# Asking for layer 1's input blocks at pick 96 and splitting two of them between picks 114 and 123

## The chip, the cores and the metric

The kernel runs on all 8 cores of one Trainium2 chip. The cores exchange nothing: each computes 32 of the 256 tokens from start to end, with weights that all of them read from memory, and the host joins the outputs. The metric is device microseconds of the slowest core. A core has a matrix engine (TensorE, PE in the profile), a vector engine (VectorE, DVE), an activation engine (ScalarE, ACT), GpSimd (POOL), and SyncE (SP), which here only issues transfers.

## The reference

Two layers, each an attention mixer and then a mixture of 16384 single-neuron experts, with 256 tokens of width 1024:

```python
for l in range(DEPTH):                       # DEPTH = 2
    h = rmsnorm(x, norm_mix[l])
    if l % 2 == 0:
        x = x + mixer_fox_diff(h, ab_w_in[j], ...)     # layer 0
    else:
        x = x + mixer_swa(h, c_w_in[j], c_sinks[j], c_w_out[j], cos, sin)   # layer 1
    h = rmsnorm(x, norm_ffn[l])
    x = x + peer_ffn(h, peer_w_q[l], peer_sub_keys[l], peer_u[l], peer_v[l])
return rmsnorm(x, norm_final)
```

Layer 1's mixer begins with `proj = h @ w_in`, with `w_in` of 1024 x 1536 (queries 1024 columns, keys 256, values 256). `peer_ffn` picks, for each token and each of 8 heads, 16 experts by the scores of product keys, and sums `gelu(u[e] . h) * weight * v[e]` over the 128 picked experts.

## The kernel before, in words

**Layer 0's experts.** In layer 0 a core works on 128 tokens, one in each partition. A pick is one expert for each of the 128 tokens; there are 128 picks, 16 for each of 8 heads, and heads are routed one after another on DVE (`routed`). For each pick POOL issues one indirect transfer (L558) which fetches 128 rows of 8 KB, `u` and `v` side by side, into one of 7 slots (`SLOTS`). POOL may issue the transfer of pick i when `pick_used` has reached i - 6, that is when TensorE has done with the pick that had the slot before. When the rows have landed, DVE multiplies the `u` half by the token's row and sums it (L1096), ACT takes gelu, weight and a diagonal matrix (L726, L727, L730), and TensorE adds the `v` half, weighted, to two accumulators of 512 columns with four fp32 passes (L1428), which then counts `pick_used` up. After the last pick DVE adds the accumulators to the rows `xo` (L1118, `x_new`).

**Weights.** The projections' weights come in blocks of 1024 x 512 fp32, 2 MB each, into a ring of 3 places, by SP's queue, in the order of `LOAD_ORDER` (`load_block`, L506 and L507). Layer 1 has three input blocks, `("in", 1, 0)` and `("in", 1, 1)` with the queries and `("in", 1, 2)` with keys and values. Their ring places are free once layer 0's query projections of the experts are done, which is ahead of most of the picks. SP waits for `pick_used` ahead of these three loads, by a count of its own, `PICKS[0] - SLOTS + 3` = 124. The next load in the order, `("out", 1, 0)`, waits until `("in", 1, 0)` has been used.

**Splits.** These projections are made of three products of rounded parts: rows and weights are each split into a part `hi` in the reduced fp32 format and the rest `lo`. A block is split in 4 quarters of 128 x 1024: ACT copies a quarter to `w_hi` (L596, `split_hi`), and the rest is made in place by a subtraction, quarter 0 of layer 1's input blocks on POOL (L544) and quarters 1 to 3 on DVE (L894). `w_hi` has two places, so block `("in", 1, 2)` can be split only when block `("in", 1, 0)` has been used. The rows are split in the same way, `h_hi` on ACT (L596) and `h_lo` on DVE (L886).

**Between the layers.** After `x_new` the order on TensorE is: transposes of the new rows (L1233), the two halves of the queries ("q" 0 and 1, each 8 products of `w_hi` with `h_hi`, 8 of `w_hi` with `h_lo`, L1260 and L1267, and then 8 of `w_lo`, L1275), keys, the first half of the values, and the transposes of the queries ("Tq", L1233). On ACT it is: quarters 0 and 1 of block `("in", 1, 0)`, `h_hi`, quarters 2 and 3, squares of the rows, all of block `("in", 1, 1)`, the copy of queries 0, block `("in", 1, 2)`. On DVE: `h_t` (L879), `h_lo`, three quarters of block 0, the inverse root (L849 to L868), three quarters each of blocks 1 and 2, then the rotation of queries and keys. Each engine keeps its written order, so what stands ahead holds up what stands behind.

Layer 1 works on 32 tokens in four copies and has 32 picks.

Of the kernel before, what the change touches and what calls it, by code (L numbers as in the profile page):

```python
# [67 lines left out]
SPLITS = {at: m for m, at in enumerate(SPLIT)}  # L68
HI_RING = 2
QUARTERS = 4  # L70
# [23 lines left out]
SLOTS = 7  # L94
# [4 lines left out]
ROUNDS = [len(heads) for heads in HEADS]  # L99
ROUND_PICKS = [[TOPK // n for n in shares] for shares in SHARES]  # L100
PICKS = [sum(picks) for picks in ROUND_PICKS]
# [5 lines left out]
def index_events(l, r):  # L107

    return sum(ROUNDS[:l]) + l + r


def picks_of(l, r):

    at = sum(ROUND_PICKS[l][:r])
    return slice(at, at + ROUND_PICKS[l][r])
# [20 lines left out]
def split(m, *quarters):  # L136
# [20 lines left out]
           [("pq", 0), ("sc", 0), ("pq", 1), ("sc", 1), ("exp", 0), ("pq", 2), ("pq", 3), ("sc", 2), ("exp", 1), ("pq", 4),  # L157
            ("gate", 0), ("pq", 5), ("add", 0), ("pq", 6), ("exp", 2), ("gate", 1), ("pq", 7), ("add", 1), ("sc", 3),
            ("gate", 2), ("add", 2), ("exp", 3), ("gate", 3), ("add", 3)]]


def picks_in(l, part):
# [98 lines left out]
def trunk(nc, x, consts, masks, scan, gains, w_f, w, keys_t, uv0, uv1, out):  # L261
    uv = [uv0, uv1]
    with ExitStack() as ctx:
# [13 lines left out]
        def sem(name):  # L277
            return ctx.enter_context(nc.semaphore(name))
# [161 lines left out]
        pick_used = sem("pick_used")  # L440
# [7 lines left out]
        def block_place(n):  # L448
            place = PLACE[n]
            return ring[:, place, :] if place < RING else ring_behind[:, place - RING, :]  # L450
# [40 lines left out]
        @block.sync  # L491
        def _(sp):
            sp.dma_start(cf[:], consts).then_inc(consts_in, 16)
            sp.dma_start(xo[:], x[0:P, :]).then_inc(x_in[0], 16)
            sp.dma_start(x_rest, x[P:T, :]).then_inc(x_in[1], 16)

            def load_gain(k):
                place = (k + 1) % 2
                sp.dma_start(gain[:, place, :], gains[k].partition_broadcast(P)).then_inc(gain_in[place], 16)

            def load_block(n):
                if BEFORE[n] is not None:
                    sp.wait_ge(mm_done, LAST_USE[BEFORE[n]] + 1)
                half = C * COLS // 2 if n in HALVED else 0
                if half:
                    sp.dma_start(block_place(n)[:, 0:half], w[n][:, 0:half]).then_inc(w_half, 16)  # L506
                sp.dma_start(block_place(n)[:, half:], w[n][:, half:]).then_inc(w_full[PLACE[n]], 16)  # L507

            for n in range(2):
                load_block(n)  # L510
            sp.dma_start(wf_s, w_f).then_inc(gates_in, 16)
            sp.dma_start(masks_in, masks).then_inc(mixer_in, 16)
            load_block(2)
            sp.dma_start(scan_s, scan).then_inc(scan_in, 16)
            load_gain(0)
            for n in LOAD_ORDER[RING:LATE_BLOCK]:
                load_block(n)
                if n == BLOCK["pq", 0, 0]:

                    assert LAST_USE[BEFORE[n]] == J["in", VF, 1]  # L520
                    sp.dma_start(keys[:], keys_t[0]).then_inc(keys_in, 16)
            sp.wait_ge(pick_used, PICKS[0] - SLOTS + 3)
            for n in LOAD_ORDER[LATE_BLOCK:]:
                if n == BLOCK["pq", 1, 0]:

                    sp.wait_ge(x_new, 2)
                    sp.dma_start(keys[:], keys_t[1]).then_inc(keys_in, 16)
                    load_gain(1)
                load_block(n)
            sp.wait_ge(h_done, 1)  # L530
            load_gain(2)
            sp.wait_ge(y_ready, 1)
            sp.dma_start(out, h_rows[0:OWN, :]).then_inc(stored, 16)
            sp.wait_ge(stored, 16)


        @block.gpsimd
        def _(pool):
            pool.memset(q_pad, 0.0).then_inc(zeroed, 1)
            def split_lo(m):  # L540

                raw, lo, hi = quarter_of(m, POOL_QUARTER[m])
                pool.wait_ge(w_hi_ready, m * QUARTERS + POOL_QUARTER[m] + 1)
                pool.tensor_tensor(lo, raw, hi.bitcast(F32), ALU.subtract).then_inc(w_lo_ready_pool, 1)  # L544

            for m in range(SPLITS["in", 1, 0]):
                split_lo(m)
            for l in range(DEPTH):
                for r in range(ROUNDS[l]):
                    pool.wait_ge(idx_ready, index_events(l, r) + (1 if r == 0 else 2))  # L550
                    for k in range(picks_of(l, r).start, picks_of(l, r).stop):
                        i = first_pick(l) + k
                        if r == 0 and k == ROUND_PICKS[l][0] // 2:
                            pool.wait_ge(idx_ready, index_events(l, r) + 2)
                        if i >= SLOTS:
                            pool.wait_ge(pick_used, i - SLOTS + 1)
                        s = i % SLOTS
                        pool.indirect_dma_start(out=slots[:, s * 2 * D:(s + 1) * 2 * D], out_offset=None, in_=uv[l],  # L558
                                                in_offset=bass.IndirectOffsetOnAxis(ap=idx[:, k:k + 1], axis=0))\
                            .then_inc(slot_full[s], 16)  # L560
                if l == 0:
                    pool.wait_ge(x_new, 2)
                    pool.memset(v_pad, 0.0)
                    split_lo(SPLITS["in", 1, 0])
                    pool.memset(q_own, 0.0).then_inc(zeroed, 1)
                    split_lo(SPLITS["in", 1, 1])
                    pool.memset(pq_t, 0.0)
                    split_lo(SPLITS["in", 1, 2])
                    pool.memset(pq_few, 0.0).then_inc(zeroed, 1)
                    for half in range(2):  # L570
                        split_lo(SPLITS["out", 1, half])

        @block.scalar
        def _(act):
# [144 lines left out]
            def picks_gates(l, r, ks):  # L719

                act.wait_ge(weight_ready, first_round(l) + r + 1)
                spread, width = (ident, P) if l == 0 else (cf[:, CF["copies"]], OWN)
                for k in ks:
                    i = first_pick(l) + k
                    act.wait_ge(dot_done, i + 1)
                    link(act.activation(gates[:, k:k + 1], dots[:, k:k + 1], ACT.Gelu_apprx_tanh))  # L726
                    link(act.activation(gates[:, k:k + 1], gates[:, k:k + 1], ACT.Copy, scale=weight[:, k:k + 1]))  # L727
                    if i >= DIAGS:
                        act.wait_ge(pick_used, i - DIAGS + 1)
                    act.activation(diag[:, i % DIAGS, 0:width], spread, ACT.Copy, scale=gates[:, k:k + 1]).then_inc(diag_ready, 1)  # L730

            def gates_of(l, part):
                for r in range(ROUNDS[l]):
# [42 lines left out]
            def split_some(at, *quarters):  # L776
                for q in quarters:
                    split_hi(SPLITS[at], q)

            split_some(("in", 1, 0), 0, 1)  # L780
            for at in H_SPLIT[2 * TT:]:
                rows_hi(*at)
            split_some(("in", 1, 0), 2, 3)
            all_squares(2, x_rows_new(0))
            split_some(("in", 1, 1), *range(QUARTERS))
            at = RSTD[2, 0]
            for half in range(2):
                bank = bank_of("q", half)[0:OWN, :]
# [40 lines left out]
        def _(dve):  # L829
# [58 lines left out]
            def split_lo(m, q):  # L888

                if q == POOL_QUARTER[m]:  # L890
                    return
                raw, lo, hi = quarter_of(m, q)
                dve.wait_ge(w_hi_ready, m * QUARTERS + q + 1)
                dve.tensor_tensor(lo, raw, hi.bitcast(F32), ALU.subtract).then_inc(w_lo_ready, 1)  # L894
# [194 lines left out]
            def pick_dots(l, ks):  # L1089

                for k in ks:
                    i = first_pick(l) + k
                    dve.wait_ge(slot_full[i % SLOTS], 16 * (i // SLOTS + 1))
                    if k >= 2:
                        dve.wait_ge(dot_done, i - 1)
                    dve.scalar_tensor_tensor(out=product[:, k % 2, :], in0=slot(i)[0], scalar=1.0, in1=h_rows[:], op0=ALU.mult,  # L1096
                                             op1=ALU.mult, accum_out=dots[:, k:k + 1]).then_inc(dot_done, 1)

            def peer(l):
                routed(l, 0)  # L1100
# [63 lines left out]
            def split_some(at, *quarters):  # L1164
                for q in quarters:
                    split_lo(SPLITS[at], q)

            for at in H_SPLIT[2 * TT:]:
                rows_lo(*at)
            split_some(("in", 1, 0), 1, 2, 3)  # L1170
            row_root(2)
            split_some(("in", 1, 1), 1, 2, 3)
            split_some(("in", 1, 2), 1, 2, 3)
            sinks = cf[:, CF["sinks"]]
            mark(dve.tensor_scalar(neg_sink, sinks, -1.0, None, ALU.mult))
# [387 lines left out]
```

## Time and profile before

| what | value |
|---|---|
| runs shown | 745.05, 748.15, 754.64 us (median 748.15) |
| profiled execution, span of the slowest core (core 4) | 736.0 us |
| spans of the eight cores | 725.5 to 736.0 us |
| the runs shown stand above that span by | 9.1, 12.2 and 18.6 us |
| PE, DVE, ACT, POOL busy | 73%, 57%, 38%, 28% of the span |
| bytes moved by core 4 | 218.71 MB, mean 297 GB/s |

The profiled execution's own device time is not listed; its span, from the first to the last instruction of the slowest core, is what the views are read from. Sums of durations are compared with the span, and a difference in the span is carried over to the median of the runs.

### The profile page before, as it was taken

How to read it: one execution, taken by the hardware profiler on the slowest of the kernel's cores; microseconds unless marked ns; L12 is line 12 of the kernel's file. 1: busy time of each engine (PE TensorE's matmuls, PEld its weight loads, DVE VectorE, ACT ScalarE, POOL GpSimd, SP SyncE). 2: the span in 40 equal slices, each digit the busy share in tenths (PEclk: the TensorE clock that was granted, in tenths of full speed). 3: DMA queues.
4: the chain of work that ended last, by engine and by line, in shares of the span. 5: the costliest groups of instructions: out<-in, count | busy, mean ns of one | idle time of the engine just before them, and what ended most of it. 6: DMA issues, size and time to landing. Idle time of an engine off the chain costs nothing.

```text
span 736.0 us, 6353 instructions; the slowest of 8 cores (725.5 to 736.0 us)
## 1 busy us (share of the span) xinstructions
PE 535.0 (73%) x1933; PEld 290.9 (40%) x1933; DVE 416.4 (57%) x1014; ACT 276.4 (38%) x735; POOL 207.0 (28%) x182
## 2 busy tenths in 40 slices
PE   4989999898476496486565764966648899788664
PEld 3768777874132132132221311322213678451110
DVE  5576444853654833835636548444428758976344
ACT  5447553134242322423422424322226731243222
POOL 1221111324233143153232331433204122334420
PEclk9999999999979889799799898999997989999999
DMA  8974245999999999999999999999995859989993
GB/s 263 308 244 160 115 162 163 312 354 303 340 319 339 337 329 337 340 321 341 330 328 344 309 336 344 331 343 340 342 342 191 313 201 323 348 304 321 338 340 131
DMA packets 28017, 218.71 MB, mean 297 GB/s; under 512 B 3120, under 2 KB 3248, under 8 KB 4304
## 3 DMA queue, kind: packets, MB, share of 16 engines
q0 software_dynamic: 23040, 167.78, 67.2%
q1 hardware_dynamic: 4944, 50.53, 20.5%
q8 instruction: 15, 0.25, 0.1%
q14 instruction: 18, 0.15, 0.1%
HBM read 218.17 MB, written 0.13 MB: 297 GB/s over the span
## 4 chain that ended last, share of the span: by engine, by line
DMA 40%; PE 31%; DVE 16%; ACT 6%; issue 6%; POOL 0%; SPq 0%; POOLq 0%; ACTq 0%; DVEq 0%
DMA slots<-uv,route 33%; PE ps_lg L1428 14%; DMA ring<-w 5%; PE ps_mm L1403 3%; DVE w_lo L894 2%; PE ps_mm L1260 2%; PE ps_mm L1267 2%; ACT L726 2%; PE ps_mm L1275 2%; ACT diag L730 1%; PE ps_lg L1352 1%; DVE product L1096 1%; DVE route L1072 1%; ACT gates L727 1%; DVE route L1069 1%
## 5 line engine op out<-in xcount | busy, mean ns | idle before, releaser
L1428 PE MATMUL ps_lg<-slots,diag 128*128 128x512 f32 (+1 forms) x640 | 318.3, 638 | 163.6 <-ACT diag L730 160.8
L1096 DVE SCALAR_TENSOR_TENSOR product<-slots,h_rows 128x1024 bf16<-128x1024 f32 x160 | 194.0, 1225 | 230.4 <-DMA slots<-uv,route 230.2
L558 POOL DMA_INDIRECT slots<-uv,route x160 | 167.9, 1049 | 356.5 <-PE ps_lg L1428 291.0
L1428 PEld LDWEIGHTS ps_lg<-slots,diag 128*128 128x128 f32 (+1 forms) x640 | 109.5, 184 | 368.1 <-ACT diag L730 245.5
L726 ACT ACTIVATE gates<-dots 128x1 f32<-128x1 f32 x160 | 31.9, 199 | 246.6 <-DVE product L1096 246.5
L544 POOL TENSOR_TENSOR w_lo<-ring,w_hi 128x1024 fp32r<-128x1024 f32 x13 | 34.0, 2613 | 118.7 <-ACT w_hi L596 118.7
L894 DVE TENSOR_TENSOR w_lo<-ring,w_hi 128x1024 fp32r<-128x1024 f32 x39 | 53.8, 1423 | 20.4 <-ACT w_hi L596 20.3
L730 ACT ACTIVATE diag<-cf,gates 128x128 f32<-128x128 f32 (+1 forms) x160 | 61.6, 385 | 5.2
L596 ACT ACTIVATE w_hi<-ring 128x1024 fp32r<-128x1024 f32 x52 | 51.8, 1048 | 15.8 <-DMA ring<-w 15.8
L727 ACT ACTIVATE gates<-gates,route 128x1 f32<-128x1 f32 x160 | 47.1, 294 | 5.2
L1260 PE MATMUL ps_mm<-w_hi,h_hi 128*128 128x512 f32 (+2 forms) x104 | 44.2, 428 | 5.1 <-ACT w_hi L596 3.6
L1403 PE MATMUL ps_mm<-h_t,ring 128*128 128x128 f32 x384 | 44.7, 276 | 2.3 <-DMA ring<-w 2.3
L1403 PEld LDWEIGHTS ps_mm<-h_t,ring 128*128 128x128 f32 x384 | 43.6, 192 | 3.1 <-DMA ring<-w 2.7
L1267 PE MATMUL ps_mm<-w_hi,h_lo 128*128 128x512 f32 (+2 forms) x104 | 42.6, 412 | 2.0 <-DVE h_lo L886 2.0
L1275 PE MATMUL ps_mm<-w_lo,h_hi 128*128 128x512 f32 (+2 forms) x104 | 26.3, 384 | 1.2 <-DVE w_lo L894 0.6
L1260 PEld LDWEIGHTS ps_mm<-w_hi,h_hi 128*128 128x128 f32 (+1 forms) x104 | 20.0, 192 | 12.5 <-issue 5.9
L726 ACT ACT_TABLE_LOAD x10 | 12.8, 1283 | 31.7 <-DVE product L1096 31.7
L1267 PEld LDWEIGHTS ps_mm<-w_hi,h_lo 128*128 128x128 f32 (+1 forms) x104 | 19.8, 191 | 8.1 <-DVE h_lo L886 2.3
L879 DVE TENSOR_TENSOR h_t<-ps_lg,cf 128x512 f32<-128x512 f32 x10 | 6.9, 691 | 25.4 <-PE ps_lg L1233 25.2
L1275 PEld LDWEIGHTS ps_mm<-w_lo,h_hi 128*128 128x128 f32 (+1 forms) x104 | 17.7, 176 | 7.1 <-DVE w_lo L894 1.5
L596 ACT ACTIVATE h_t<-ps_mm 128x256 f32<-128x256 f32 (+1 forms) x12 | 3.9, 323 | 39.5 <-PE ps_mm L1403 30.3
L1403 PEld LDWEIGHTS ps_mm<-h_t,ring_behind 128*128 128x128 f32 x128 | 14.6, 192 | 1.3 <-issue 1.3
(189 smaller groups left out, 474.9 us busy)
## 6 DMA issues: line engine op xcount, KB each, us to landing
ring<-w SPq DMA_DIRECT2D x17, 2048.0 KB, 10.0
ring<-w SPq DMA_DIRECT2D x4, 1024.0 KB, 11.9
ring_behind<-w SPq DMA_DIRECT2D x2, 2048.0 KB, 16.1
slots<-uv,route POOLq DMA_INDIRECT x160, 16.1
keys<-keys_t SPq DMA_DIRECT2D x2, 1024.0 KB, 12.2
gain<-gains SPq DMA_DIRECT2D x3, 512.0 KB, 13.8
route<-masks SPq DMA_DIRECT2D x1, 640.0 KB, 20.5
xo<-x SPq DMA_DIRECT2D x1, 512.0 KB, 5.7
```

The lines of the kernel that those rows point to most:

```text
L558: pool.indirect_dma_start(out=slots[:, s * 2 * D:(s + 1) * 2 * D], out_offset=None, in_=uv[l], in_offset=bass.IndirectOffsetOnAxis(ap=idx[ ...
L596: return act.activation(dst, src, ACT.Copy, scale=scale)
L726: link(act.activation(gates[:, k:k + 1], dots[:, k:k + 1], ACT.Gelu_apprx_tanh))
L727: link(act.activation(gates[:, k:k + 1], gates[:, k:k + 1], ACT.Copy, scale=weight[:, k:k + 1]))
L730: act.activation(diag[:, i % DIAGS, 0:width], spread, ACT.Copy, scale=gates[:, k:k + 1]).then_inc(diag_ready, 1)
L894: dve.tensor_tensor(lo, raw, hi.bitcast(F32), ALU.subtract).then_inc(w_lo_ready, 1)
L1096: dve.scalar_tensor_tensor(out=product[:, k % 2, :], in0=slot(i)[0], scalar=1.0, in1=h_rows[:], op0=ALU.mult, op1=ALU.mult, accum_out=dots ...
L1260: pe.matmul(bank, rows_hi[:, c], hi[:, c], start=(c == 0 and not begun), stop=False)
L1267: pe.matmul(bank, rows_lo[:, c], hi[:, c], start=False, stop=False)
L1275: ins = pe.matmul(bank, rows_hi[:, c], lo[:, c], start=False, stop=(c == C - 1))
L1403: ins = pe.matmul(bank[:, b * P:(b + 1) * P], w[:, c, at:at + P], h_t[:, c, 0:P], start=(c == 0), stop=(c == C - 1))
L1428: ins = pe.matmul(ps_lg[0:width, half, :], diag[:, i % DIAGS, 0:width], slot(i)[1][:, half * COLS:(half + 1) * COLS], start=(k == 0), stop ...
```

## The change

SP waits for `pick_used` 96 in place of 124 ahead of layer 1's three input blocks. ACT splits the quarters of blocks `("in", 1, 0)` and `("in", 1, 1)` one at a time, each behind the diagonal of one of the picks 114 to 121, and DVE makes its three quarters of each block behind the dot products of picks 116 to 123 (a quarter's rest two picks after its `hi`; quarter 0 is POOL's). POOL makes its two quarters right behind the issue of the last gather, ahead of its wait for `x_new`. The splits of these two blocks between the layers are dropped. Block `("in", 1, 2)` is split where it was.

```diff
+NEXT_FROM = PICKS[0] - 32
+SPLIT_FROM = ROUND_PICKS[0][0] * (ROUNDS[0] - 1) + 2
+EARLY_SPLITS = {SPLIT_FROM + n: (half, q) for n, (half, q) in enumerate((half, q) for half in range(2) for q in range(QUARTERS))}
...
-            sp.wait_ge(pick_used, PICKS[0] - SLOTS + 3)
+            sp.wait_ge(pick_used, NEXT_FROM)
...
                 if l == 0:
+                    for half in range(2):
+                        split_lo(SPLITS["in", 1, half])
                     pool.wait_ge(x_new, 2)
                     pool.memset(v_pad, 0.0)
-                    split_lo(SPLITS["in", 1, 0])
                     pool.memset(q_own, 0.0).then_inc(zeroed, 1)
-                    split_lo(SPLITS["in", 1, 1])
                     pool.memset(pq_t, 0.0)
                     split_lo(SPLITS["in", 1, 2])
...
                     act.activation(diag[:, i % DIAGS, 0:width], spread, ACT.Copy, scale=gates[:, k:k + 1]).then_inc(diag_ready, 1)
+                    if l == 0 and k in EARLY_SPLITS:
+                        half, q = EARLY_SPLITS[k]
+                        split_hi(SPLITS["in", 1, half], q)
...
-            split_some(("in", 1, 0), 0, 1)
             for at in H_SPLIT[2 * TT:]:
                 rows_hi(*at)
-            split_some(("in", 1, 0), 2, 3)
             all_squares(2, x_rows_new(0))
-            split_some(("in", 1, 1), *range(QUARTERS))
...
                                              op1=ALU.mult, accum_out=dots[:, k:k + 1]).then_inc(dot_done, 1)
+                    if l == 0 and k - 2 in EARLY_SPLITS:
+                        half, q = EARLY_SPLITS[k - 2]
+                        split_lo(SPLITS["in", 1, half], q)
...
             for at in H_SPLIT[2 * TT:]:
                 rows_lo(*at)
-            split_some(("in", 1, 0), 1, 2, 3)
             row_root(2)
-            split_some(("in", 1, 1), 1, 2, 3)
             split_some(("in", 1, 2), 1, 2, 3)
```

## Rows read from the trace of the kernel before

**Rows 1.** The page: mean busy tenths of the core's DMA engines in 40 slices.
```profile
DMA  8974245999999999999999999999995859989993
```

**Rows 2.** DMA view, window 448 to 536 us, gathers alone: packets, bytes, mean rate.
```profile
DMA packets 4093, 29.85 MB, mean 339 GB/s; under 512 B 451, under 2 KB 451, under 8 KB 451
```

**Rows 3.** DMA view, 536.5 to 549.34 us: sum, then each queue's packets, MB, share.
```profile
DMA packets 591, 4.33 MB, mean 338 GB/s; under 512 B 69, under 2 KB 69, under 8 KB 69
...
q0 software_dynamic: 320, 2.24, 51.0%
q1 hardware_dynamic: 270, 2.09, 47.4%
```

**Rows 4.** DMA view, 547 to 549.34 us, each queue.
```profile
q1 hardware_dynamic: 106, 0.85, 103.9%
q0 software_dynamic: 8, 0.02, 1.8%
```

**Rows 5.** DMA view, 549.34 to 565 us, SP's queue.
```profile
q1 hardware_dynamic: 306, 4.20, 74.0%
```

**Rows 6.** Timeline: start, us, engine, line, operation; in brackets idle before and its releaser.
```profile
449.90 0.94 POOL L558 DMA_INDIRECT slots<-uv,route  x1 [2.13 <-PE ps_lg L1428]
...
525.83 1.98 PE L1428 MATMUL ps_lg<-slots,diag 128*128 128x512 f32 x4 [1.22 <-ACT diag L730]
...
528.09 0.94 POOL L558 DMA_INDIRECT slots<-uv,route  x1 [2.27 <-PE ps_lg L1428]
...
536.54 0.33 SPq L506 DMA_DIRECT2D ring<-w  x1
...
549.34 1.23 DVE L1096 SCALAR_TENSOR_TENSOR product<-slots,h_rows 128x1024 bf16<-128x1024 f32 x1 [5.75 <-DMA slots<-uv,route]
...
551.62 3.52 PE L1428 MATMUL ps_lg<-slots,diag 128*128 128x512 f32 x4 [5.00 <-ACT diag L730]
```

**Rows 7.** Chain of waits from 549 us on: start, us, what.
```profile
557.30 3.04 DVE h_lo L886 x2
560.35 5.61 DVE w_lo L894 x3
...
568.19 9.13 DVE w_lo L894 x6
...
579.30 0.62 PE ps_mm L1233 x8
...
593.00 0.43 PE ps_tr L1263
...
599.40 0.23 PE ps_tr L1260
```

**Rows 8.** Timeline: the copy of queries 0, released by their last product.
```profile
568.29 0.68 ACT L596 ACTIVATE slots<-ps_mm,rstd 32x512 f32<-32x512 f32 x1 [3.21 <-PE ps_mm L1275]
```

**Rows 9.** Windows: busy us of PE, PEld, DVE, ACT, POOL; granted clock; DMA share; GB/s.
```profile
464.00:468.00 4.00, 4.00 (x10) 1.71 (x10) 2.10 (x4) 0.90 (x3) 1.99 (x2) 1.00 0.99 320
...
560.00:565.00 5.00, 4.60 (x11) 1.88 (x12) 5.00 (x4) 4.91 (x8) 2.69 (x2) 0.50 0.18 75
```

**Rows 10.** Views of single lines: ns min/median/max, first and last start; L886 of 0 to 40 us.
```profile
L894 DVE TENSOR_TENSOR w_lo<-ring,w_hi x39: 1209/1220/3443, 14.1 to 594.5; 128x1024 fp32r<-128x1024 f32 x39
L596 ACT ACTIVATE w_hi<-ring x52: 1038/1047/1085, 12.3 to 593.1; 128x1024 fp32r<-128x1024 f32 x52
L544 POOL TENSOR_TENSOR w_lo<-ring,w_hi x13: 2348/2564/2912, 17.3 to 594.2; 128x1024 fp32r<-128x1024 f32 x13
L1096 DVE SCALAR_TENSOR_TENSOR product<-slots,h_rows x160: 1216/1225/1286, 148.9 to 724.6; 128x1024 bf16<-128x1024 f32 x160
L886 DVE TENSOR_TENSOR h_lo<-h_t,h_hi x4: 682/684/686, 11.7 to 13.5; 128x512 fp32r<-128x512 f32 x4
L558 POOL DMA_INDIRECT slots<-uv,route x29: 936/936/1066, 441.0 to 528.1; - x29
...
DMA to landing us min/median/max: 11.6/16.8/21.2
```

## The prediction, made before the change was run

> **What bounds the kernel now.** I read the page's slices first. The DMA line [rows 1] stands at 9 from the eighth slice to the thirtieth, some 129 to 552 us: the end of layer 0's weights, then its gathers, and behind them the three block loads. The DMA view of 448 to 536 us, where only gathers move, gives the rate: 339 GB/s [rows 2]. A pick is 128 x 8 KB = 1.049 MB, so a pick takes 3.09 us of transfer. Against that, per pick, DVE has 1.23 us, PE 1.98 [rows 6, 10], and ACT three small instructions. No engine is near the pace; bytes are.
>
> The timeline gives the places. The gather issued at 449.90 is the one that `pick_used` 96 releases (26 issues lie between it and the last at 528.09, both included; the slots make these picks 102 to 127) [rows 6]. So the changed wait ends at about 449.9 in place of 536.54, where SP now asks for the first block [rows 6]. The last dot product starts at 549.34 [rows 6]; I call that t0.
>
> What the three loads cost now is read from the DMA views around t0. From 536.5 to 549.34 gathers moved 2.24 MB and the loads 2.09 MB, at 338 GB/s together [rows 3]: no faster than gathers alone. The last 2.34 us ahead of t0 moved loads alone (0.85 MB against 0.02) [rows 4], so a landing is seen some 2.3 us after its last bytes. Behind t0 another 4.20 MB of loads followed [rows 5]. Thus two thirds of the loads' 6.29 MB now move behind t0, beside the end of the pick loop and the first work between the layers.
>
> That stretch is read from the chain of waits: the last pick's matmuls, the sum, `h_lo` to 560.34, subtractions of block 0 to 565.96, the root, subtractions of blocks 1 and 2 from 568.19 to 577.32, and the query transposes at 579.30 [rows 7]. From t0 to there it is 29.96 us.
>
> **The change part by part.**
>
> *The loads move ahead of the last gathers.* It is the same number of bytes on the same busy engines, so what moved behind t0 now moves ahead of it, and t0 moves back. Lower bound: only the 4.20 MB of [rows 5], at 339 GB/s, 12.4 us. Upper bound: the 0.85 MB of [rows 4] with them, 5.05 MB, 14.9 us, if the 2.3 us of landing stays. A gain or nothing would need spare rate beside the gathers, which [rows 3] exclude. Between the bounds nothing speaks for an end: t0 moves by +13.5 us. Four issues on SP go with them; nothing waits behind them on SP, as the next load waits for queries 0 in either order.
>
> By the Trainium skill, "DMA: Bandwidth & Descriptors", section "Where 436 GB/s comes from", HBM limits a core to about 358 GB/s when both cores of a pair stream. By that figure the mixed 12.58 MB would take an estimated 35.1 us in place of 37.1, and t0 would move by 11.5. The trace's mixed rate is 338 [rows 3], and the sum stays with it.
>
> *The splits go between the picks.* ACT: 8 copies of 1.05 us, one a pick; DVE: 6 subtractions of 1.22, so 2.45 us a pick with the dot; both under 3.09 [rows 2, 10]. Behind an ACT copy stands the next pick's gelu, behind a subtraction the next dot; the next rows come later than either ends. What hides them is also the queue: a gather takes 16.8 us from issue to landing and 3.09 to move [rows 10], so a slot released 13 us late still starves nothing. The load must have landed by pick 114: requested at 450, with half of the rate it is there by 487, while pick 114 comes 13 picks ahead of t0, at 509 even without the delay. POOL's two subtractions (2.56 us each) come behind the last issue, some 21 us ahead of t0 [rows 6], and can slow a DVE subtraction to 3.44 [rows 10]; for three quarters that is 6.7 us late, which four picks without splits (1.86 us spare each) take up. Cost: nothing, at worst 2 us.
>
> *What t0 is followed by.* Four gains, each with its bounds.
> - Last pick's matmuls: now 3.52 us at half clock behind 5.00 us of idle, where a pick in the steady pace takes 1.98 [rows 6]. In the changed kernel the last pick comes in that pace: -1.5, fairly sure.
> - `h_lo`: 3.04 us for two [rows 7], beside a POOL subtraction; alone they take 0.68 each [rows 10]. POOL then only clears memory: -1.7, at least 0.
> - Queries 0: the granted clock was 0.50 at 560 to 565 [rows 9], the 1.2 GHz level. The same products follow each other at 0.43 us at half clock and 0.23 at full [rows 7]. Queries 0 have 16 up to the `w_lo` products: -2.2 if PE keeps its clock, 0 if the short gaps before them let it fall, which I hold as likely as not: -1.1.
> - From the end of queries 0 (about 568.1, ahead of the copy at 568.29 [rows 8]) to the transposes: now 11.2 us, waiting for DVE. With block 1 ready, PE has 24 products of 512 columns (5.5 us) and 36 of 256 columns at half of that (4.3): 9.8. Block 2 is late next: its copies start after queries 0 are copied, 0.9 us, take four times 0.97, and DVE's last quarter ends 7.1 us after queries 0, just ahead of its use at 7.4. So -1.4, bounds 0 and -1.6.
>
> The subtractions of block 0 cost nothing now beyond this: queries 0 need 16 products before `w_lo`, and these end at 566.2, when the subtractions (565.96 [rows 7]) are done. This is why 6 subtractions and 8 copies less give so little. Sum: -5.7, bounds -1.5 and -6.8.
>
> *Later.* Output and expert blocks of layer 1 are asked for when queries 0, queries 1 and the values are done, as before; from there all moves with the chain.
>
> **Sum:** +13.5 - 5.7 = +7.8 us, bounds +5.6 and +15.4 with the 2 us. The span goes from 736.0 to 743.8. The median of the runs shown is 748.15, 12.2 above that span, and the runs spread over 9.6 us; carried over, 755.9 us, said as 756.
>
> **The rivals.**
>
> *Hidden loads (faster).* If gathers were held by their seven slots or by latency, not bytes, loads would ride along free. Then t0 would fall to what it is without loads: 2.09 MB ahead of t0 at 338 GB/s are 6.2 us less, and with the -5.7 the time is -11.9, 736. For it: the loads alone moved 4.20 MB in 11.4 us, 368 GB/s, so 339 is not the engines' most. Against: mixed they did not (338 [rows 3]). Chance 0.09. Half hidden, the time stands near 746, and I count that with the forecast's low end.
>
> *Loads and gathers disturb each other (slower).* Place: the 37 us behind 449.9 in which two queues mix. Price: 12.58 MB by the rate there. The only mixed rate seen is over 12.8 us; the lowest four-microsecond stretch near is 320 GB/s [rows 9], and at that rate t0 moves 2.2 us more: 758. It ends more than 2% slower where the rate is under 285 (44.1 us for 37.1, +7.0 on +7.8). Nothing in [rows 1] falls so far. At 285 the time is 763. Chance 0.05.
>
> *The chain gains almost nothing.* The clock falls earlier than in the steady pace, POOL's clearing slows `h_lo`, and block 2 is late: only the -1.5 stays, +12, 760. Chance 0.16; that clock at 1.2 GHz for the first products behind the last pick is seen now [rows 9] speaks for it, the missing idle of 5 us against it.
>
> **How the numbers follow.** The forecast (753 to 759) has 0.70, the small-gain rival 0.16, hidden loads 0.09, disturbed loads 0.05. About 2% is what a measurement of this kernel tells from no change, 15 us. The forecast and the third rival lie under it unless the runs' own spread adds to them: I give 0.09 for slower, of it 0.04 from the second rival. Hidden loads end at 1.6% faster, so faster has 0.02, and the same 0.89. For the range: +2 and +14 on the median take in the forecast and most of the third rival, and the runs' spread widens it by some 2 us on each side: 747 to 764.
>
> **What would show each step.** The three loads issued near 450 us, picks some 6 us apart for 37 us behind, then 3.1 again. The last dot product near 563 (12 to 15 later on each core). ACT and DVE idle ahead of the picks 114 to 123 still ended by landings, not by each other. The last pick's matmuls at 1.98 us, `h_lo` near 1.4 in all, queries 0 at 0.23 or 0.43 a product, and 23 to 27 us from the last dot to the query transposes. Wrong would be: a mixed rate well above 339 GB/s; picks 114 to 127 that wait for DVE or ACT; or a last dot that moves by less than 10 us.

## The result and the profile after

The changed kernel took 769.28 us (median of 4 runs, 765.39 to 770.29) beside 750.43 for the kernel before: a ratio of 1.0255, 95% interval 1.0135 to 1.0374. It is slower, by 1.4 to 3.7% with that interval, which leaves open whether by more than the 2% that the prediction named, and above the top of the range (764). In all four runs of the changed kernel, and in 22 of 38 later runs of the kernel before, a pair of neighbouring cores or several had a mean granted clock under 0.91 and longer spans; a run without such a pair is called undisturbed below. So the causes are read from stretches of the cores, and not from these times.

The view of cores of the profiled execution (span, mean granted clock):

```profile
core 4: 741.4 us, clock 0.934
...
core 6: 765.5 us, clock 0.885
core 7: 766.8 us, clock 0.890
```

The run that this profile belongs to took 768.67 us, 1.9 above its longest span. Core 7 starts its first dot product at 159.43 us, where it started at 149.69 before, and needs 11.3 us more for the picks up to 96: 21 us, ahead of anything that was changed. The windows of core 7 from 30 to 188 us, the kernel before first and the changed one second (busy us of PE, PEld, DVE, ACT, POOL; granted clock; DMA share; GB/s), show a clock of 0.99 and of 0.81:

```profile
30.00:188.00 158.00, 144.80 (x786) 114.50 (x785) 89.49 (x229) 72.38 (x165) 34.74 (x26) 0.99 0.68 231
30.00:188.00 158.00, 153.46 (x760) 126.93 (x759) 84.72 (x223) 70.13 (x156) 28.40 (x18) 0.81 0.65 206
```

The first load that the change moves is issued only at 446 us (core 4, below).

So I cut each core's span at its dot products (starts from the timeline, means of eight cores of one profiled execution, us). The change acts in the third and fourth column; the first, the second and the last have the same instructions in all kernels. The kernel before was profiled once, and all stretches below are set against that execution.

| kernel | first dot | pick 0 to 96 | pick 96 to 127 | 127 to layer 1's first | layer 1's picks | third + fourth, against before |
|---|---|---|---|---|---|---|
| before | 148.3 | 301.7 | 94.1 | 83.1 | 92.2 | |
| changed | 152.4 | 307.6 | 109.6 | 76.9 | 94.2 | +9.3 |
| changed, again | 151.9 | 302.8 | 108.1 | 77.4 | 92.7 | +8.3 |
| changed, third | 159.0 | 307.1 | 108.7 | 76.5 | 93.5 | +8.0 |

The gathers' end moved back by 14.0 to 15.5 us and 5.7 to 6.6 came back behind it. Core 4, whose clock was not lowered, shows how. The DMA view of 447 to 484 us, where [rows 2] showed gathers alone (packets, MB, share):

```profile
DMA packets 1392, 12.26 MB, mean 331 GB/s; under 512 B 153, under 2 KB 153, under 8 KB 153
...
q0 software_dynamic: 815, 5.95, 49.7%
q1 hardware_dynamic: 576, 6.29, 49.5%
```

The three loads (q1, all 6.29 MB of them) took half of the engines for 37 us, and the sum was 331 GB/s, not more than the gathers have alone. In these 37 us 5.95 MB of gathers moved, where 12.5 would have at 339 GB/s. Then the timeline of the end of the picks:

```profile
446.40 0.33 SPq L511 DMA_DIRECT2D ring<-w  x1
...
540.25 0.94 POOL L563 DMA_INDIRECT slots<-uv,route  x1 [1.36 <-PE ps_lg L1434]
...
543.09 1.22 DVE L899 TENSOR_TENSOR w_lo<-ring,w_hi 128x1024 fp32r<-128x1024 f32 x1
...
543.49 1.63 POOL L563 DMA_INDIRECT slots<-uv,route  x1 [2.31 <-PE ps_lg L1434]
545.15 4.64 POOL L549 TENSOR_TENSOR w_lo<-ring,w_hi 128x1024 fp32r<-128x1024 f32 x2
545.16 5.72 DVE L1101 SCALAR_TENSOR_TENSOR product<-slots,h_rows 128x1024 bf16<-128x1024 f32 x1 [0.85 <-DMA slots<-uv,route]
...
560.68 1.23 DVE L1101 SCALAR_TENSOR_TENSOR product<-slots,h_rows 128x1024 bf16<-128x1024 f32 x1 [1.59 <-DMA slots<-uv,route]
...
562.97 1.99 PE L1434 MATMUL ps_lg<-slots,diag 128*128 128x512 f32 x4 [0.58 <-ACT diag L735]
```

The first load is issued at 446.40, the last dot product (549.34 in [rows 6]) starts at 560.68, and it waits for its gather: 1.59 us of idle, ended by the DMA. One dot product took 5.72 us in place of 1.23: it starts 0.01 us behind the start of POOL's two subtractions and ends 1.09 us behind their end. The last pick's matmuls take 1.99, as in the steady pace, where [rows 6] had 3.52. And the chain of waits behind it, to set against [rows 7]:

```profile
567.15 0.64 ACT h_hi L601
567.81 0.70 DVE h_lo L891
568.55 0.43 PE ps_mm L1273
568.98 0.43 PE ps_mm L1266
...
573.77 1.85 PE ps_mm L1281 x8
579.33 1.85 PE ps_mm L1281 x8
583.09 0.96 PE ps_mm L1281 x8
...
585.48 0.63 PE ps_mm L1239 x8
```

DVE's subtractions of weights have left the chain: between `h_lo` and the query transposes it is PE alone. From the last dot product to the transposes it is 24.8 us, 29.96 before; in the means of eight cores 24.0 and 30.0.

### The profile page after: what moved, and what is told of

Same layout as the page of the kernel before. It is cut to its first block, busy times and chain, and to the rows that moved or that the text cites. A ratio compares the mean times of both kernels' runs of the same rounds, so it can differ in the third digit from the quotient of the medians.

```text
span 766.8 us, 6353 instructions; the slowest of 8 cores (741.4 to 766.8 us)
## 1 busy us (share of the span) xinstructions
PE 562.0 (73%) x1933; PEld 309.8 (40%) x1933; DVE 415.4 (54%) x1014; ACT 277.1 (36%) x735; POOL 208.9 (27%) x182
## 3 DMA queue, kind: packets, MB, share of 16 engines
q1 hardware_dynamic: 4944, 50.53, 20.7%
## 4 chain that ended last, share of the span: by engine, by line
DMA 43%; PE 30%; DVE 10%; issue 10%; ACT 5%; POOL 2%; SPq 0%; POOLq 0%; ACTq 0%; DVEq 0%
DMA slots<-uv,route 40%; PE ps_lg L1434 10%; PE ps_mm L1409 4%; PE ps_mm L1266 3%; PE ps_mm L1273 3%; PE ps_mm L1281 3%; DMA ring<-w 2%; PE ps_lg L1358 1%; POOL w_lo L549 1%; ACT L731 1%; ACT diag L735 1%; POOL slots L563 1%; ACT gates L732 1%; DVE route L1074 1%; DVE route L1077 1%
## 5 line engine op out<-in xcount | busy, mean ns | idle before, releaser
L1434 PE MATMUL ps_lg<-slots,diag 128*128 128x512 f32 (+1 forms) x640 | 328.7, 656 | 176.2 <-ACT diag L735 176.2
L1101 DVE SCALAR_TENSOR_TENSOR product<-slots,h_rows 128x1024 bf16<-128x1024 f32 x160 | 198.5, 1252 | 247.7 <-DMA slots<-uv,route 247.7
L563 POOL DMA_INDIRECT slots<-uv,route x160 | 170.2, 1064 | 386.5 <-PE ps_lg L1434 322.3
L1434 PEld LDWEIGHTS ps_lg<-slots,diag 128*128 128x128 f32 (+1 forms) x640 | 113.1, 189 | 388.2 <-ACT diag L735 265.2
L899 DVE TENSOR_TENSOR w_lo<-ring,w_hi 128x1024 fp32r<-128x1024 f32 x39 | 51.2, 1343 | 27.3 <-ACT w_hi L601 27.2
L1266 PE MATMUL ps_mm<-w_hi,h_hi 128*128 128x512 f32 (+2 forms) x104 | 46.2, 448 | 5.7 <-ACT w_hi L601 4.0
L1409 PE MATMUL ps_mm<-h_t,ring 128*128 128x128 f32 x384 | 48.8, 292 | 0.0
L1409 PEld LDWEIGHTS ps_mm<-h_t,ring 128*128 128x128 f32 x384 | 47.8, 207 | 0.4 <-issue 0.4
L1273 PE MATMUL ps_mm<-w_hi,h_lo 128*128 128x512 f32 (+2 forms) x104 | 44.7, 433 | 0.3 <-DVE h_lo L891 0.3
L1281 PE MATMUL ps_mm<-w_lo,h_hi 128*128 128x512 f32 (+2 forms) x104 | 28.4, 412 | 0.4 <-POOL w_lo L549 0.4
## 6 DMA issues: line engine op xcount, KB each, us to landing
ring<-w SPq DMA_DIRECT2D x4, 1024.0 KB, 11.7
```

The costliest lines, as they stand in the source:

```text
L1266: pe.matmul(bank, rows_hi[:, c], hi[:, c], start=(c == 0 and not begun), stop=False)
L1273: pe.matmul(bank, rows_lo[:, c], hi[:, c], start=False, stop=False)
L1281: ins = pe.matmul(bank, rows_hi[:, c], lo[:, c], start=False, stop=(c == C - 1))
L1409: ins = pe.matmul(bank[:, b * P:(b + 1) * P], w[:, c, at:at + P], h_t[:, c, 0:P], start=(c == 0), stop=(c == C - 1))
L1434: ins = pe.matmul(ps_lg[0:width, half, :], diag[:, i % DIAGS, 0:width], slot(i)[1][:, half * COLS:(half + 1) * COLS], start=(k == 0), stop ...
```

## The experiments

**The changed kernel again**, twice, without an edit.

> The changed kernel again. Bytes theory: from the dot product of pick 96 to that of pick 127 some 109 us on every core (95 before), from there to layer 1's first dot product 75 to 78 us (83 before), so some 8 us more than before once the stretches that the change doesn't touch are equal; time near 758 beside 748 to 752. Rival, the early loads cost more than their bytes: the time stays 17 to 20 us above before in executions whose first 96 picks take what they take before.

Measured: 759.65 us beside 752.08, in the other comparison 763.0 beside 754.14 (medians; no interval was given for either); the stretches stand in the table. Third and fourth column gave +8.3 and +8.0. In the first of the two comparisons there are undisturbed runs of both: 744.52 us, one run of the changed kernel, beside 735.99, 738.45 and 739.22 for the kernel before, 6.1 us above the middle one.

> The changed kernel in five rounds. Bytes theory: +14.0 us from the dot product of pick 96 to that of pick 127 and -5.7 us from there to layer 1's first dot product, so 6 to 10 us above before, a ratio of 1.008 to 1.013. Rival, the first comparison's 1.0255 is the change's own: ratio above 1.02.

The differences of the medians are 7.6 and 8.9 us, 1.0 and 1.2%. What the first comparison showed beyond that came from the executions compared: in its profile the columns that the change doesn't touch are 12 us longer in sum than before. The lowered clock can be a part of that only: cores 2 and 3 had 0.93, and needed 7.9 and 9.9 us more than before for the picks up to 96. What lowers a pair's clock, and what held up these two, no run shows, and both stay open.

**Few bytes.** The changed kernel with each of the three loads cut to a sixteenth, so it leaves out most of layer 1's input weights. In the loader:

```diff
+                end = C * COLS
+                if n in LITTLE:
+                    end = half + 256 - half // 16
...
-                sp.dma_start(block_place(n)[:, half:], w[n][:, half:]).then_inc(w_full[PLACE[n]], 16)
+                sp.dma_start(block_place(n)[:, half:end], w[n][:, half:end]).then_inc(w_full[PLACE[n]], 16)
```

> The changed kernel, but each of the three block loads moves only a sixteenth of its bytes (0.39 MB in place of 6.29 in all), so that layer 1's queries, keys and values are made from what lay in the ring; splits and waits stay. Bytes theory: the dot product of pick 127 comes some 17 us earlier than in the changed kernel, 90 to 92 us after that of pick 96, the stretch to layer 1's first dot product stays at 75 to 78, and the time is some 10 us below before. Rival, splits between the picks hold up the gathers: 96 to 127 stays above 100 us and the time near the changed kernel's.

Measured: 91.9 us from 96 to 127, 77.6 behind; 731.92 us, ratio 0.9704 (0.9609 to 0.9798). These stretches explain 7.7 us, 1.0%, and the undisturbed runs differ by about as much: 730.14 (median of three) beside 738.45, 8.3 us. The DMA view of core 4, 446 to 485 us:

```profile
q0 software_dynamic: 1707, 12.41, 92.7%
q1 hardware_dynamic: 576, 0.39, 4.8%
```

The same 576 packets of loads, the same splits between the picks, and 12.41 MB of gathers move in 39 us, where the changed kernel moved 5.95 in 37. The stretch of 91.9 us is 90.0 where hardly a load goes ahead of the last gathers (below), and 108.1 to 109.6 in the changed kernel. So the bytes held the gathers up, and at most 1.9 us are left for the splits and the second queue.

**Loads early, splits where they were.** One line: `sp.wait_ge(pick_used, PICKS[0] - 32)`.

> The kernel before with its loads at pick 96 and all splits where they were. Bytes theory: 96 to 127 takes 109 us as in the changed kernel, the stretch to layer 1's first dot product 80 to 82 (83 before; only the last pick's clock is gained), time 12 to 14 us above before. Rival, the splits are what costs: 96 to 127 under 104 us and the time within 5 us of before.

Measured: 108.1 and 81.6; 750.98 us, ratio 1.0163 (1.0117 to 1.0209). The undisturbed runs give +12.0 (750.5, median of eight, beside 738.45), the stretches +12.5. So 14.0 of the third column is the loads' alone, and the early splits cost the gathers between nothing and 1.5 us (108.1 to 109.6 with them). Behind the picks, core 4's chain has the subtractions still in it:

```profile
565.89 3.04 DVE h_lo L886 x2
568.93 5.60 DVE w_lo L894 x3
...
576.76 9.13 DVE w_lo L894 x6
...
587.87 0.62 PE ps_mm L1233 x8
```

**One block early, two at pick 126.**

```diff
-            sp.wait_ge(pick_used, PICKS[0] - SLOTS + 3)
+            sp.wait_ge(pick_used, PICKS[0] - 32)
             for n in LOAD_ORDER[LATE_BLOCK:]:
+                if n == BLOCK["in", 1, 1]:
+                    sp.wait_ge(pick_used, PICKS[0] - 2)
```

> The kernel before with only block 0 of layer 1's input asked for at pick 96 and the two others at pick 126; splits where they were. Bytes theory, a price per byte: one third of the bytes goes ahead of the last dot product, so 96 to 127 takes 90 plus 6.2, 96 us, and the stretch behind it 81.5 to 83. Rival, a price for mixing two queues at all, whatever the bytes: 96 to 127 above 100 us.

Measured: 96.1 and 81.6; 752.17 us beside 754.14, no interval; the one undisturbed run of each took 737.13 and 738.0. With none, one and three blocks ahead of the last gathers the stretch is 90.0, 96.1 and 108.1 us: 2.9 us for each MB, and no price for mixing as such.

**Loads later, at pick 126**, again one line, in two comparisons.

> The kernel before with its loads two picks later, at pick 126 in place of 124, all else as before. Bytes theory: fewer load bytes go ahead of the last dot product, so 96 to 127 takes 91 to 92 us in place of 95; the stretch behind it grows by 0 to 2 us as blocks land later; time 1 to 4 us below before. Rival, the gathers' end is set by latency and not by shared bytes: 96 to 127 stays at 95 and the time at before's or above it by the later landing.

Measured: 90.0 and 83.2; 736.54 us beside 752.08, undisturbed 734.45 and 735.37 beside 738.45 (middle of three). The third column fell below the expected 91 to 92.

> The kernel before with its loads at pick 126, in five rounds. Bytes theory: 96 to 127 takes 90 us (94 before), the stretch behind it 83 as before, so 2 to 5 us below before, ratio 0.993 to 0.998. Rival, the gain of the first look was chance: ratio within 0.998 to 1.002.

Measured: 89.9 and 83.4; 748.4 beside 754.14, undisturbed 735.0 beside 738.0, one run each. Neither comparison gave an interval; the stretches agree on 4.0 and 3.9 us less than before. The chain of core 0 in the first shows what is late next, block 2 of the input:

```profile
546.09 21.23 DMA ring<-w
...
569.38 4.86 DVE w_lo L894 x3
```

**POOL's two quarters late**, the changed kernel with these two behind the wait for the new rows.

> The changed kernel with POOL's two quarters back behind its wait for the new rows; all else as in the changed kernel. In the changed kernel one dot product of the last picks takes up to 6 us beside POOL's two subtractions. If the seven slots cover that: 96 to 127 stays at 108 us with every dot product at 1.2 to 1.3 us, and the stretch behind it is 77 to 79, as the rest of the rows is again made beside a POOL subtraction. Rival, the stall holds up the end of the gathers: 96 to 127 takes 104 to 106 us and the time falls by 2 to 4.

Measured: 108.1 and 81.8; 766.96 us beside 754.14, no interval. The first half held: no dot product stands any more, and the gathers end no earlier, so the slots had covered the stall of 5.72 us. The second did not: I expected 77 to 79, and in sum the gain of the early splits was gone (81.6 without any). On core 4, POOL first, then the chain:

```profile
559.96 2.35 POOL L549 TENSOR_TENSOR w_lo<-ring,w_hi 128x1024 fp32r<-128x1024 f32 x1
...
562.74 2.33 POOL L549 TENSOR_TENSOR w_lo<-ring,w_hi 128x1024 fp32r<-128x1024 f32 x1
```

```profile
560.42 5.21 DVE h_lo L891 x2
565.67 0.63 PE ps_mm L1273
```

The rests of the rows took 5.21 us beside two POOL subtractions; in the changed kernel, beside POOL's memory clears only, two took 1.47 in the timeline. PE's queries wait for them. In means of eight cores (timeline), PE's first product with `h_lo` starts 11.7 us behind the last dot product, where the kernel with early loads alone has 9.5 and the changed one 8.2. From the end of queries 0 to the transposes it is 9.8, 11.5 and 9.8 us. So the copies and DVE subtractions taken out still gave their 1.7 us there, and the rests of the rows beside POOL took 2.2 back.

**POOL behind the rows.** Loads at 126, and in POOL's order the first three clears, then `pool.wait_ge(h_lo_ready, len(H_SPLIT))`, then its three quarters.

> The kernel before with its loads at pick 126, and POOL's three quarters of layer 1's input blocks held until the rests of the rows are made (its memory clears go ahead of them). If a DVE subtraction stands still while POOL subtracts, the rests of the rows take 1.4 us for two in place of 3.0, and the stretch from the dot product of pick 127 to layer 1's first is 81.5 to 82.5 (83.3 with the loads at 126 alone); 96 to 127 stays at 90; time 4 to 6 us below before. Rival, the slow subtraction is DVE's own (its operands): no change, 83.3.

Measured: 89.6 and 84.3; 738.08 us beside 742.68, ratio 0.9939 (0.9913 to 0.9965). The stretch did not shorten: 83.2 and 83.4 with the loads at 126 alone. Core 0, DVE and POOL:

```profile
546.77 1.29 DVE L886 TENSOR_TENSOR h_lo<-h_t,h_hi 128x512 fp32r<-128x512 f32 x2 [0.52 <-ACT h_hi L596]
547.98 5.71 DVE L894 TENSOR_TENSOR w_lo<-ring,w_hi 128x1024 fp32r<-128x1024 f32 x3
553.61 2.36 DVE L868 TENSOR_TENSOR newton<-sums 128x1 f32<-128x1 f32 x1
```

```profile
548.15 3.32 POOL L544 TENSOR_TENSOR w_lo<-ring,w_hi 128x1024 fp32r<-128x1024 f32 x1 [0.97 <-DVE h_lo L886]
553.50 2.45 POOL L544 TENSOR_TENSOR w_lo<-ring,w_hi 128x1024 fp32r<-128x1024 f32 x1 [2.03 <-ACT w_hi L596]
```

The rows' rests took 1.29 as expected, but the wait moved into the next three subtractions, which took 5.71 (three alone take 3.5, by the four in 4.62 below), and into the first instruction of the root, 2.36 beside POOL's next subtraction.

**DVE alone.** Loads at 126, POOL's three quarters given to DVE.

```diff
-POOL_QUARTER = [0 if at[:2] == ("in", 1) else QUARTERS - 1 for at in SPLIT]
+POOL_QUARTER = [QUARTERS if at[:2] == ("in", 1) else QUARTERS - 1 for at in SPLIT]
```

(with the counts that PE waits for, and POOL's three calls dropped)

> The kernel before with its loads at pick 126, and all four quarters of layer 1's three input blocks subtracted on DVE, none on POOL. If DVE stands still while POOL subtracts (2.4 us a quarter, against 1.2 on DVE itself), the shared work was no gain: DVE's 12 quarters and the rests take 1.4 + 14.6 us and the root 2.3, 18.3 in place of 20.1, and the stretch behind the dot product of pick 127 is 81 to 82; time 4 to 6 us below before. Rival, DVE takes 3 quarters more at 1.2 to 1.4 us and ends later: 84 to 87.

Measured: 90.0 and 81.7; 733.57 us beside 742.68, ratio 0.9871 (0.9843 to 0.9899), the lowest ratio of the kernels that leave nothing out; part of it is the loads at 126. The stretches explain 5.5 us of the 9.1 between the medians (8.4 between undisturbed ones); there is no profile of the kernel before from that comparison, so the rest is open. Core 0:

```profile
547.39 1.43 DVE L885 TENSOR_TENSOR h_lo<-h_t,h_hi 128x512 fp32r<-128x512 f32 x2
548.74 4.62 DVE L893 TENSOR_TENSOR w_lo<-ring,w_hi 128x1024 fp32r<-128x1024 f32 x4
```

Four quarters on DVE take 4.62 us, less than three beside POOL (5.60 to 5.71), and the stretch behind the last dot product is 81.7 where the loads at 126 alone have 83.2 and 83.4. What ends the chain there is now the landing of block 2:

```profile
541.13 20.33 DMA ring<-w
561.48 1.06 ACT w_hi L595
562.57 4.64 DVE w_lo L893 x4
```

## Why the prediction was right or wrong

**The step that failed** is the last one, the way from the sum to the time: the term "the runs' spread widens it by some 2 us on each side". The sum itself, +7.8 between pick 96 and layer 1's first dot product, measured +9.3, +8.3 and +8.0, and 6.1 between undisturbed runs. But the medians lie 18.9 us apart, and in the changed kernel's profile 12 us are in the columns that the change doesn't touch. In the later comparisons the runs of the kernel before spread over 13.5, 20.7 and 24.4 us, not over 9.6. I carried +7.8 onto the median of runs that stood 12.2 us above the profiled span, as if the changed kernel's runs would stand the same 12.2 above theirs. Around a span lie 1.9 us, so those runs must have had longer spans than the profiled one. The sign was in the rows before: the profiled span was 9.1 us under the fastest run. The chance of 0.09 for slower was too low for the same reason.

**The gathers' end.** Predicted +13.5 between 12.4 and 14.9; measured +14.0 and +14.6 in the repeats, +15.5 in the first profile, just above the upper bound. The two ends of the sum came from bytes behind the last dot product, and the price per byte holds (one, three and no blocks early). It came near the upper end because the loads ahead of the last dot product had cost little: with the loads at 126 the stretch is 4.1 us shorter (94.1 to 90.0), where the hidden-loads rival put 6.2. By the Trainium skill ("DMA: Bandwidth & Descriptors", section "Where 436 GB/s comes from") the limit of 358 GB/s would have made it an estimated 11.5. The mixed stretch moved 331, and the measurement decides. Of the rivals, hidden loads fell with it, and disturbed loads too: 331 and 340 GB/s (the loads-only kernel) stand beside 339 for gathers alone. The 368 GB/s that I gave for the loads alone was misread: the first 11.4 us behind the last dot product moved 4.07 MB, 357 GB/s. Pick spacing in the mix was up to 9.3 us on core 4, where I had said 6.

**The stretch behind.** To the transposes predicted -5.7; measured -6.0, -5.9 and -6.1 in means of eight cores, and to layer 1's first dot product -6.2, -5.7 and -6.6. The terms came out one by one. The first two, to PE's first product with `h_lo`, were -3.2 and measured -3.0 to -3.1; the two `h_lo` take 1.47 in place of 3.04, predicted 1.4. The last pick's gain of 1.5 came with the loads alone too (81.6). Queries 0 were -1.1 and measured -1.3 to -1.5: in the three profiles PE's granted clock over them is 1.00 on 15 of 24 cores and 0.76 to 0.80 on nine, a part of the stretch at the 1.2 GHz level, where the kernel before had 0.64 to 0.77 on all eight. On core 4 the products run at 0.43 us up to 572 us, then at 0.23. From the end of queries 0 to the transposes it is 9.8 us, as predicted. The third rival (a gain of only 1.5) fell. The bound of -6.8 was added up wrongly, the terms give -7.0.

**A term that was mis-sized.** I let POOL slow a DVE subtraction to 3.44 us; a dot product beside two of POOL's took 5.72. It cost next to nothing, because a slot released late was covered by the queue, as the sum had it: the kernel with POOL late has no such stall, and its gathers end no earlier (108.1).

**What POOL is worth.** I saw POOL in the `h_lo` term alone, and as one subtraction. The kernel with POOL late shows that two of them beside these rows turn that term from a gain into a loss of 2.2 us, while the term behind queries 0 stands.

## What to carry to other kernels

In a stretch that transfers bound, moving a load earlier makes the last of the other transfers later by its bytes (here 2.9 us for each MB); ask first which bytes the end of the stretch really waits for, and let all others go behind it. Before dividing elementwise work between DVE and POOL, look at what a DVE instruction takes while POOL's runs: here three quarters on DVE and one on POOL took longer than four on DVE. And take the spread of executions from the spans of the cores before setting a range: an effect of 1% is not to be seen in times of runs that differ by 2 to 3%.

## What the runs showed of the hardware

A DVE instruction with two operands in SBUF stood still through POOL's subtractions, both of them where they followed each other: 5.72 us for 1.23, and 5.21 for 1.37 (twice 0.68 in [rows 10]). Beside POOL's memory clears two such took 1.47. It goes the other way too: a gather's issue on POOL, 0.94 us in [rows 10], took 1.63 beside one of DVE's early subtractions. Of the last eight issues on each of the changed kernel's eight cores, 29 of the 32 with such a subtraction beside them took over 1.1 us, and none of the 32 without. The Trainium skill says in "SBUF — State Buffer", section "SBUF: two separate sides", that DVE and GpSimd share a pair of ports as an exclusive lock: who starts first holds it for the whole instruction, against a DVE instruction with two SBUF inputs only if GpSimd's reads SBUF. These durations agree with it.
